# Routing ahead of the experts per token tile, row places during the experts, and one barrier per stage

**Trace summary.** One profiled execution on the slowest core, in us unless ns is written; L12 is line 12 of the kernel. 1 busy time (PEld: TensorE's weight loads), 2 busy tenths in 40 slices (PEclk: granted clock), 3 DMA queues, 4 the chain that ended last, 5 costly groups with the idle time before them and its releaser, 6 DMA issues. The chain is left out here.

```text
span 2631.1 us, 32018 instructions
## 1 busy us (share of the span) xinstructions
PE 2254.8 (86%) x13532; PEld 1652.5 (63%) x13532; DVE 795.7 (30%) x1618; ACT 472.6 (18%) x822; POOL 200.4 (8%) x170
## 2 busy tenths in 40 slices
PE   8899878879997998969987975988888889888884
PEld 6798767768884777757874434655555555555542
DVE  7452155233311787433243214111111111111102
ACT  2222213131220444221221011000000000000001
POOL 0710000000000000740000001000000000000001
PEclk9999989989996999979998987999999999999997
DMA  9443203232315000424253432999999999999997
GB/s 276 163 139 102 75 1 114 79 113 65 120 59 153 10 21 18 165 88 162 70 115 112 145 125 96 421 426 426 426 426 426 427 426 426 426 427 426 426 426 279
DMA packets 143443, 580.39 MB, mean 221 GB/s; under 512 B 29730, under 2 KB 52374, under 8 KB 109462
## 3 DMA queue, kind: packets, MB, share of 16 engines
q1 hardware_dynamic: 129539, 429.38, 43.3%
q0 software_dynamic: 12608, 144.74, 13.3%
q10 hardware_dynamic: 1152, 4.19, 0.4%
HBM read 540.46 MB, written 37.63 MB: 220 GB/s over the span
## 5 line engine op out<-in xcount | busy, mean ns | idle before, releaser
L447 PE MATMUL ps<-w_parts,u_parts 128*128 128x512 f32 (+3 forms) x2016 | 424.4, 372 | 9.9 <-DVE w_parts L416 9.9
L2510 PE MATMUL ps<-mem,mem_u 128*64 128x256 f32 x2880 | 338.5, 388 | 84.0 <-DMA mem<-in_expert_w_up 78.0
L447 PEld LDWEIGHTS ps<-w_parts,u_parts 128*128 128x128 f32 x2016 | 364.0, 189 | 67.6 <-issue 11.0
L2510 PEld LDWEIGHTS ps<-mem,mem_u 128*64 128x64 f32 x2880 | 221.2, 139 | 205.4 <-issue 115.9
L416 DVE TENSOR_TENSOR w_parts<-w_raw,w_parts 128x2048 fp32r<-128x2048 f32 (+3 forms) x76 | 172.6, 2273 | 409.8 <-ACT w_parts L411 409.8
L2595 DVE TENSOR_TENSOR mem_c<-mem_c,ps 128x256 f32<-128x256 f32 x64 | 26.9, 421 | 757.2 <-issue 701.7
L411 ACT CAST w_parts<-w_raw 128x2048 fp32r<-128x2048 f32 (+3 forms) x76 | 134.7, 1776 | 472.9 <-PE ps L447 209.4
L445 PE MATMUL ps<-u_parts,w_parts 128*128 128x512 f32 x768 | 177.1, 392 | 3.0 <-DVE w_parts L416 3.0
L1239 PE MATMUL ps<-w_parts,u_parts 128*128 128x512 f32 x768 | 176.5, 392 | 0.0
L2523 PE MATMUL ps<-mem,mem_c 128*64 128x512 f32 x736 | 166.3, 593 | 5.1 <-DMA mem<-in_expert_w_down 4.6
L2510 PE MATMUL ps<-mem_u 128*64 128x256 f32 x1216 | 142.7, 388 | 31.4 <-DMA mem_u<-in_expert_w_up 28.5
(11 more groups left out here) (347 smaller groups left out, 2262.1 us busy)
## 6 DMA issues: line engine op xcount, KB each, us to landing
mem<-in_expert_w_down SPq DMA_DIRECT2D x46, 2048.0 KB, 36.0
mem<-in_expert_w_up SPq DMA_DIRECT2D x45, 2048.0 KB, 36.2
mem<-in_expert_w_gate POOLq DMA_DIRECT2D x43, 2048.0 KB, 14.1
mem_u<-in_expert_w_up SPq DMA_DIRECT2D x19, 2048.0 KB, 35.6
mem_u<-in_expert_w_down SPq DMA_DIRECT2D x18, 2048.0 KB, 36.0
mem_u<-in_expert_w_gate POOLq DMA_DIRECT2D x18, 2048.0 KB, 14.0
w_raw<-in_od_w_in SPq DMA_DIRECT2D x18, 1024.0 KB, 5.0
ypad<-mem_u SPq DMA_DIRECT2D x128, 128.0 KB, 33.5
```

What stands on the lines that cost most here:

```text
L447: mm = pe.matmul(out, u[:, x, ku, g.t * P:(g.t + 1) * P], w[y][:, kk, :], start=first, stop=last)
L2510: mm = pe.matmul(ps[SLOTS * h:SLOTS * (h + 1), bank, 0:256], x[:, kk, :], w[:, kk, 256 * h:256 * (h + 1)], start=kk == 0, stop=kk == KD - 1)
```

**Old kernel.**

- time, median of 3 runs: 2629.19 us (2627.54 to 2629.56)
- the profiled execution: time, span: 2632.9 us, 2631.1 us
- TensorE busy: 2254.8 us (86%)
- VectorE, ScalarE, GpSimd busy: 795.7, 472.6, 200.4 us
- mean granted TensorE clock of the span: 0.946
- bytes moved by DMA: 580.39 MB, mean 221 GB/s
- DMA rate in the 40 slices, from the 26th: 421 to 427 GB/s, 279 in the last

**Reference program.**

```python
merged = gates[..., :D_MODEL] * y_f + gates[..., D_MODEL:] * y_s
x = x + merged @ w_out[i]
hn = _rmsnorm(x, ffn_norm_g[i])
x = x + _hier_moe(hn, ...)          # 64 experts of 1024 -> 512 -> 1024, float32
...
g_prob = softmax(ht @ wg + bg)                        # 8 groups
p_g, g_idx = lax.top_k(g_prob, 1)
e_logits = (ht @ we + be).reshape(t, 8, 8)
e_sel = e_logits of the chosen group
top_l, top_i = lax.top_k(e_sel, 2)
gate_w = p_g * softmax(top_l)
expert = g_idx * 8 + top_i
...                                                   # rows sorted by expert, in blocks
a = silu(xb @ w_gate[e]) * (xb @ w_up[e])
return a @ w_down[e]
...
y = y_pad[dest] * w_s                                 # gathered back, weighted, summed
```

**Patch.**

`mix_out` works tile by tile: the projection of the second weight chunk is interleaved with the turning of the tiles that are already normalised and with their logits; square, root and scale are done for each tile as its sums are complete. The ranks come from one matmul of 256 columns with three more added to it; counts follow. On VectorE the choice of experts is done ahead of the softmax pieces; gate weights, block starts and places are moved into a class `Route`, whose steps `moe` calls on VectorE after experts 24, 28, 32 and 36. Some tiles have other places in SBUF, and the loads of the first three expert parts wait until the merged rows are turned. `end_phase` clears the semaphores of the stage before last ahead of its barrier, and has one barrier.

```diff
     def end_phase(self):
+        self.nc.clear_and_free_semaphores(self.old_sems)
         self.nc.all_engine_barrier()
-        self.nc.clear_and_free_semaphores(self.phase_sems)
-        self.nc.all_engine_barrier()
-        self.phase_sems = []
+        self.old_sems, self.phase_sems = self.phase_sems, []
...
             load_weights(k, sp, "mix_out")
+            sp.wait_ge(m_T, KD)
             for n in range(3):
                 load_expert_part(k, sp, n)
...
         @block.tensor
         def _(pe):
+            def turn(m):
+                pe.wait_ge(gained, m + 1)
+                if m >= 2:
+                    pe.wait_ge(hn_out, 2 * (m - 1))
+                for j in range(2):
+                    for kk in range(4):
+                        t = pe.transpose(k.ps[:, 2 * (m % 2) + j, kk * P:(kk + 1) * P],
+                                         hn[:, m, (4 * j + kk) * P:(4 * j + kk + 1) * P], k.ident)
+                    t.then_inc(hn_T, 1)
+
+            def logits(m):
+                pe.wait_ge(hn_out, 2 * (m + 1))
...
+                for kk in range(KD):
+                    mm = pe.matmul(k.ps[:, 4, (EG + NE) * m:(EG + NE) * (m + 1)], hnT[:, kk, m * P:(m + 1) * P], wr[:, kk, :],
+                                   start=kk == 0, stop=kk == KD - 1)
+                mm.then_inc(lg_mm, 1)
...
+            project(1, 0)
+            project(1, 1)
+            turn(0)
+            project(1, 2)
+            turn(1)
+            logits(0)
+            project(1, 3)
+            turn(2)
+            logits(1)
+            logits(2)
+            turn(3)
+            logits(3)
 
             pe.wait_ge(m_ok, 1)
             pe.wait_ge(done, 1)
+            pe.matmul(k.ps[:, 5, 0:NT * NE], before, M.rearrange("p t e -> p (t e)"), start=True, stop=False)
+            for b in range(NT - 1):
+                n = NT - 1 - b
+                mm = pe.matmul(k.ps[:, 5, NE * (b + 1):NE * NT], ones, spread(M[:, b, :], 1, n), start=False,
+                               stop=b == NT - 2)
+            mm.then_inc(r_mm, 1)
             for m in range(NT):
-                for b in range(m):
-                    pe.matmul(k.ps[:, 4, NE * m:NE * (m + 1)], ones, M[:, b, :], start=b == 0, stop=False)
-                pe.matmul(k.ps[:, 4, NE * m:NE * (m + 1)], before, M[:, m, :], start=m == 0, stop=True)
-            for m in range(NT):
-                mm = pe.matmul(k.ps[:, 5, 0:NE], ones, M[:, m, :], start=m == 0, stop=m == NT - 1)
-            mm.then_inc(r_mm, 1)
+                mm = pe.matmul(k.ps[:, 6, 0:NE], ones, M[:, m, :], start=m == 0, stop=m == NT - 1)
+            mm.then_inc(c_mm, 1)
...
         @block.scalar
         def _(act):
+            def take(m):
+                for j in range(2):
+                    act.wait_ge(hn_T, 2 * m + j + 1)
+                    act.copy(hnT[:, 4 * j:4 * j + 4, m * P:(m + 1) * P], k.ps[:, 2 * (m % 2) + j, :]
+                             .rearrange("p (k s) -> p k s", k=4)).then_inc(hn_out, 1)
+                act.copy(k.hn_parts[:, 0, m, :, :], by_part[:, m, :, :]).then_inc(hn_high, 1)
...
             for m in range(NT):
+                act.wait_ge(added, NT + m + 1)
+                if m:
+                    act.wait_ge(rooted, m)
+                act.activation(squares, h[:, m, :], ACT.Square, accum_out=ss[:, m:m + 1]).then_inc(squared, 1)
+                act.wait_ge(squared, m + 1)
+                act.activation(sd[:, m:m + 1], ss[:, m:m + 1], ACT.Sqrt, scale=1.0 / D, bias=eps[:, 0:1]
+                               ).then_inc(rooted, 1)
+                if m:
+                    take(m - 1)
+            take(NT - 1)
...
+            act.wait_ge(c_mm, 1)
+            act.copy(k.route.cnt, k.ps[:, 6, 0:NE]).then_inc(c_out, 1)
+            act.wait_ge(c_out, 1)
...
         @block.vector
         def _(dve):
...
                     dve.tensor_tensor(hs, hs, k.ps[:, 4 * n + m, :], ALU.add).then_inc(added, 1)
+                    if n:
+                        dve.wait_ge(rooted, m + 1)
+                        k.link(dve, dve.reciprocal(rs[:, m:m + 1], sd[:, m:m + 1]))
...
+                        dve.scalar_tensor_tensor(out=hn[:, m, :], in0=h[:, m, :], scalar=rs[:, m:m + 1], in1=gain,
+                                                 op0=ALU.mult, op1=ALU.mult).then_inc(gained, 1)
...
+            tt(lg, k.ps[:, 4, 0:NT * (EG + NE)].rearrange("p (t n) -> p t n", t=NT), spread(br, 1, NT), ALU.add)
...
             dve.tensor_tensor(M, OH[0], OH[1], ALU.add).then_inc(m_ok, 1)
+            dve.tensor_tensor(eg, gl, spread(sm[:, 0, :], 2, EG), ALU.subtract).then_inc(ge_ok, 1)
+            dve.tensor_tensor(sm[:, 3, :], sm[:, 2, :], sm[:, 1, :], ALU.subtract).then_inc(ex_in, 1)
+            dve.wait_ge(m_ok, 1)
+            dve.wait_ge(r_mm, 1)
+            k.link(dve, dve.scalar_tensor_tensor(out=k.rk, in0=k.ps[:, 5, 0:NT * NE].rearrange("p (t e) -> p t e", t=NT),
+                                                 scalar=1.0, in1=M, op0=ALU.add, op1=ALU.mult))
+            k.link(dve, dve.tensor_scalar(k.rk, k.rk, -1.0, None, ALU.add))
             dve.wait_ge(ge_out, 1)
             k.link(dve, dve.tensor_reduce(sm[:, 4, :], eg, AX_X, ALU.add))
...
                 if e % FOUR == 3 and e // FOUR + 2 < n_groups:
                     choose(e // FOUR + 2)
+                if e == 24:
+                    k.route.weights(dve)
+                if e == 28:
+                    k.route.blocks(dve)
+                if e == 32:
+                    k.route.places(dve, 0)
+                if e == 36:
+                    k.route.places(dve, 1)
             last.vector(dve)
```

More of the change, by code:

```diff
@@ L179, in __init__ @@
         self.ps = ctx.enter_context(nc.psum_tensor("ps", [P, 8, 512], F32))
-        self.phase_sems = []
+        self.phase_sems, self.old_sems = [], []
         self.w_loaded = [self.lasting_sem(f"w_loaded{i}") for i in range(NRING)]
@@ L2052, in mix_mid @@
     tmp = view(k, Z0 + 10496, 2, S)
-    k.merged = view(k, Z0 + 12544 - 1024, NT, D)
+    k.merged = view(k, U0 + 4096, NT, D)
     sig = view(k, U0 + 2048, 4, S)
@@ L2192, in mix_out @@
     hnT = view(k, Y0 + 4096, KD, S)
-    mT = view(k, Z0 + 4096, KD, S)
+    mT = view(k, Z0 + 12288, KD, S)
     gain = view(k, Z0 + 8192, D)
@@ L2198, in mix_out @@
     lg = view(k, Z0 + 10896, NT, EG + NE)
-    R0 = Z0 + 11520 - 336
+    R0 = Z0 + 11184
     oh_g = view(k, R0, NT, EG)
@@ L2205, in mix_out @@
     pick = view(k, R0 + 192, NT, EG, EPG)
[L2206 to L2216, removed]
+    M = view(k, R0 + 448, NT, NE)
+    before = view(k, R0 + 704, P)
+    ones = view(k, R0 + 832, P)
+    k.route = Route(k)
+    OH, sm = k.route.OH, k.route.sm
     K0 = ROUTE
@@ L2224, in mix_out @@
     k.iota = view(k, K0 + 408, NE)
-    n1 = Norm(k, "norm_ffn", h, NT, scratch=squares, stat=0, dst=hn)
+    ss, sd, rs, eps = (k.stat[:, 4 * i:4 * i + 4] for i in range(4))
     first = first_chunk(k, "mix_out")
     k.part_loaded = [k.lasting_sem(f"expert_part_loaded{i}") for i in range(N_HOMES)]
[L2228 to L2232, removed]
+    (small, h_in, m_T, m_a, m_v, bank, added, eps_set, squared, rooted, gained, hn_T, hn_out, lg_mm, ge_ok, ge_out, ex_in,
+     ex_out, m_ok, r_mm, c_mm, c_out, done, hn_high, hn_low) = (k.sem("out_" + n) for n in
+              ("small", "h_loaded", "turned", "copied_act", "copied_dve", "bank_done", "added", "eps_set", "squared",
+               "rooted", "gained", "hn_turned", "hn_copied", "logits", "group_shifted", "group_exp", "pair_in", "pair_exp",
+               "chosen", "ranked", "counted", "count_copied", "ones_set", "hn_high", "hn_low"))
     with nc.Block() as block:
@@ L2243, in _ @@
             sp.dma_start(k.iota, d["iota"]).then_inc(small, 16)
+            sp.dma_start(before, d["before"]).then_inc(small, 16)
             load_weights(k, sp, "mix_out")
+            sp.wait_ge(m_T, KD)
             for n in range(3):
                 load_expert_part(k, sp, n)
-            sp.wait_ge(m_T, KD)
-            sp.dma_start(before, d["before"]).then_inc(small, 16)
             for n in range(3, 5):
@@ L2259, in _ @@
         def _(pool):
-            pool.wait_ge(m_T, KD)
             pool.memset(ones, 1.0).then_inc(done, 1)
@@ L2268, in _, with project @@
         def _(pe):
+            def project(n, m):
+                w = view(k, k.slot(first + n), KD, 512)
+                for kk in range(KD):
+                    mm = pe.matmul(k.ps[:, 4 * n + m, :], mT[:, kk, m * P:(m + 1) * P], w[:, kk, :], start=kk == 0,
+                                   stop=kk == KD - 1)
+                mm.then_inc(bank if m < NT - 1 else k.chunk_used, 1)
+            def turn(m):
[9 more added lines that the diff above has]
+                pe.wait_ge(hn_out, 2 * (m + 1))
+                if m == 0:
+                    pe.wait_ge(small, 16 * 7)
+                for kk in range(KD):
+                    mm = pe.matmul(k.ps[:, 4, (EG + NE) * m:(EG + NE) * (m + 1)], hnT[:, kk, m * P:(m + 1) * P], wr[:, kk, :],
```

(99 more changed lines are left out.)

**After the run.** Faster: a run takes 1.5% less time than it did.

The changed kernel takes 2590.78 us (median of 4 runs, 2589.49 to 2593.56) against 2629.38 us for the kernel before (4 runs, 2627.54 to 2633.27): a ratio of 0.9852, 95% interval 0.9837 to 0.9867. By the medians that is 38.6 us less. The two profiled executions have spans of 2631.1 and 2587.7 us, 43.4 us apart; the one before (2632.9 us) is among the longest of its runs, the one after (2589.49 us) the shortest.

The account below looks back on a forecast made before the run. Bound by a chain of dependent steps from the routing stage's last projection to the first selection matrices, then by the experts' weight stream. Savings of 14, 2, 3.5, 14 and 7 us, together 41 of 2629, gave 2587 us (2576 to 2600).

Parts of the forecast that it names:

- tiles normalised and turned under the projection: Routing stage: three tiles normalised, two turned during the projection, delaying it some 4.5 us; about 10 us remain behind; saves 14 us.
- the choice of experts would lose one of two hold-ups beside GpSimd: Expert choice: an addition or two go, and a small VectorE operation is likely held up once, not twice; 2 us.
- The ranks by wide matmuls: Routing stage, 1597.8 to 1604.1 us before: small matmuls become four wider ones with the counts behind them; saves 3.5 us.
- 20 small rank and count matmuls: The prediction's count of the matmuls from 1597.8 to 1604.1 us, to be replaced by four wider ones.
- The places: End of routing stage, until 1620.3 us: VectorE's blocks and places leave, about 2 us remains; saves 14 us.
- the moved work is free among the experts: Experts: the moved work, 16 us, falls to a VectorE idle under the transfers and costs nothing.
- The barrier: Borders between stages: 0.6 us for a barrier with its clearing, out of a 1.9 us step, twelve times; saves 7 us.

**Why the prediction was right, and where its terms were off.**

The main cause of the shorter time (2590.8 us and not 2629.4, 38.6 us less) is a shorter chain of dependent steps between the last projection and the first expert. The experts are bound by their weights: the stretch from the first load that waits for a freed buffer to the last expert's weights moved 425 GB/s in both kernels and lasted 942.7 and 943.1 us. What ends earlier ahead of it ends the kernel earlier. From the residual's load to the first selection matrix of the experts, the routing stage with its border took 127.0 us before and 87.6 us after. Taken singly, the parts bear this out: with the places worked out ahead of the experts again this stage was 13.2 us longer and the kernel took 2606.4 us, 15.6 us more than the changed one; with the four token tiles handled together again the stage was 20.3 us longer and the kernel took 2610.3 us, 19.5 us more. (By the ratios to the kernel before, run beside each, the two losses are 14.2 and 17.9 us.) From the first selection matrix to the end it was 1008.9 us before, 1011.0 us after, 1011.7 us and 1009.5 us in those two.

Point by point:

- That tiles normalised and turned under the projection save 14 us net was right in kind and too small: it was 16.0 us. Behind the last projection's add the logits came after 8.9 us and not 28.4 us, where about 10 us were forecast; the projection was 3.5 us longer, where 4.5 us were. More was left behind the projection than the last tile's steps: the third tile's turn and the second and third tiles' logits too. The last tile was scaled at 1557.58 us and turned from 1558.92 us, so these held it back by 1.3 us. With the tiles together again the stage lost 20.3 us: these 16.0 us, 2.9 us in the choice of experts, and 1.5 us of a slower TensorE at the stage's start.
- That the choice of experts would lose one of two hold-ups beside GpSimd, 2 us, was right in kind and 1 us too small: it went from 11.5 to 8.5 us. Before, two small VectorE operations took 2.20 and 2.77 us while GpSimd subtracted four tiles in a row; after, GpSimd had three of its four tiles behind it, and one operation took 2.12 us.
- The ranks by wide matmuls were forecast at 3.5 us and gave 3.6 us by the traces (6.4 and 2.8 us); no run has them alone. The "20 small rank and count matmuls" are a misreading that left the time as it was: the kernel before issued ten for the ranks and four for the counts, which its trace shows as 20 and 8 records.
- The places were forecast at 14 us; by the traces the piece behind the ranks fell from 16.1 to 1.9 us, 14.2 us. That the moved work is free among the experts was right as far as the traces show: VectorE was busy 13 us longer in a stretch that lasted as long.
- The barrier was mis-sized: forecast 0.6 us at each of twelve borders, 7 us; with it alone the kernel took 2629.7 us against 2632.4 us, 0.9987 of it, 3.4 us less (1.1 to 5.8), and by the traces the twelve borders together shrank by 3.9 us. The estimate took 0.6 us of a 1.9 us border for a barrier with its clearing, but the clearing did not leave the chain: it runs on GpSimd behind the meeting of engines with which the stage's block ends, ahead of the barrier that is left. Only one meeting a border went, 0.33 us at ten of the twelve, and at three borders a longer clearing took that back.

So the total, 41 us forecast (its terms add up to 40.5), came out near the measured 38.6 us in part by luck: the forecast pieces of the routing stage gave 36.8 us by the traces and not 33.5, and the barriers 3.9 and not 7. The forecast of 2587 us is also a little lower than 41 us under the 2629 us of the kernel before.

The profiled pair shows more: there the experts began 45.4 us earlier. Besides the pieces and the borders this holds 1.6 us of a faster TensorE at the stage's start, which can't be put down to the change (see the last section), and 3 us ahead of the routing stage, where runs of one kernel differ by more: those of the kernel before lay between 2627.5 and 2637.9 us. About 2 us seem lost again behind the start of the experts (1008.9 and 1011.0 us to the end), but the five profiled kernels lie between 1008.9 and 1011.7 us there, so it isn't shown that the change costs them.

The hold-up beside GpSimd can be read off the timelines (start us, us, engine, line, operation). In the kernel before:

```profile
1580.91 11.30 POOL L2264 TENSOR_TENSOR hn_parts<-mem,hn_parts 128x1024 fp32r<-128x1024 f32 x4 [78.76 <-ACT hn_parts L2318]
...
1587.26 2.20 DVE L2327 TENSOR_TENSOR mem_u<-mem_u 128x32 f32<-128x32 f32 x1
```

In the changed kernel:

```profile
1562.67 2.85 POOL L2258 TENSOR_TENSOR hn_parts<-mem,hn_parts 128x1024 fp32r<-128x1024 f32 x1 [0.75 <-ACT hn_parts L2331]
1562.73 0.46 DVE L2359 TENSOR_TENSOR mem_u<-ps,mem_u 128x288 f32<-128x288 f32 x1 [5.14 <-PE ps L2285]
1563.22 0.19 DVE L2387 TENSOR_REDUCE mem_c<-mem_u 128x4 f32<-128x32 f32 x1
1563.44 2.12 DVE L2359 TENSOR_TENSOR mem_u<-mem_u,mem_c 128x32 f32<-128x32 f32 x1
...
1566.05 0.19 DVE L2359 TENSOR_TENSOR mem_u<-mem_u,mem_c 128x32 f32<-128x32 f32 x1
```

The operation with two inputs from SBUF, the on-chip memory, took 2.12 us in the changed kernel, until about the end of GpSimd's at 1565.52 us, and 0.19 us once GpSimd was idle; the one with an input from PSUM, the matmuls' output memory, and the reduction with one input were not held. The Trainium skill, page "SBUF — State Buffer", section "Who interferes with whom", says that a VectorE instruction with two SBUF inputs contends with a GpSimd instruction that reads SBUF, that the shared ports are an exclusive lock, that issue order decides who blocks, and that an instruction with at most one SBUF input outside the two-port modes does not contend. The trace agrees: GpSimd's began first, at 1562.67 us, and the VectorE operation took 2.12 us against 0.19 us.

**What to carry to other kernels.**

Ahead of a stage that is bound by a stream of transfers, count the chain from the last heavy matmul to the first freed buffer: what is taken from it comes off the end, here 20.3 us of stage for 19.5 us of time, and 13.2 for 15.6, as near as runs that differ by some microseconds can show. Steps whose results are needed only at the end belong under that stream, where 13 us of VectorE work showed no cost. Before costing a barrier, look at what stands beside it at the border: a clearing that is still serial stays in the chain.

**What the runs showed of the hardware that was not expected.**

Squares and roots on ScalarE alternate tile by tile after the change, with copies between them, and the table was loaded once, 1.28 us, ahead of the first root; the later roots took 0.29 us each without a load. So copies and squares between two roots needed no load here. The Trainium skill, page "ScalarE: Activation LUTs", section "Table sets: the hidden batching unit", says that cheap functions such as the copy are part of every table set; the trace agrees for the copies, with that one load.

The turns of the merged rows at the start of the routing stage are the same 32 matmuls in every kernel here, and TensorE had been idle for about 3 us ahead of them in each. Their time differed all the same, and with it the granted clock over the 8 us from the stage's start:

| kernel | turns, us | granted clock, share of full speed |
|---|---|---|
| before | 6.62 | 0.61 |
| before, with the one barrier alone | 6.58 | 0.62 |
| changed, with the tiles together again | 6.54 | 0.63 |
| changed | 5.06 | 0.81 |
| changed, with the places back | 3.68 | 1.00 |

The last three have the same code up to there, so the 1.6 us between the kernel before and the changed one can't be put down to the change. What set the clock there was not tried.
